# Three tiles' first picks gathered as plain rows and partly added by GpSimd, the last tile finished in halves, the last gains formed earlier, in one transformer layer

## The diff under test

First picks: tiles 0 and 1 (`t < SUMMED`) are gathered as before. For tiles 2, 3 and 4 the first pick is gathered plainly into `first_rows[t]`, parts of `rk_r` that the token buffers held (hence one wait on "xT"). Tile 2's two picks are added by VectorE. Tiles 3 and 4 (`t >= ADDED`) are added by GpSimd, two adds each behind all of its gathers; VectorE waits for `s_added` there. Last tile: its product is formed in two halves of 512 columns, each with a store of its own. Last scales: the scale of the gain of expert 15 stands on ScalarE ahead of that expert's gate exponentials, and VectorE adds the other part of the gains of experts 14 and 15 ahead of the last gate. The counts of `s_yout` and `s_ydma` are raised to `NT + 1` for a round.

```diff
@@ sync engine, load_experts
-                for t in range(NT):
-                    sp.wait_ge(s_yout, r * NT + t + 1)
+                for t in range(NT - 1):
+                    sp.wait_ge(s_yout, r * (NT + 1) + t + 1)
                     sp.dma_start(y_prompt[0] if t == 0 else y_sample[0, (t - 1) * P:t * P, :], acc[:, t]).then_inc(s_ydma, 16)
+                for h in range(2):
+                    hs = slice(h * 512, (h + 1) * 512)
+                    sp.wait_ge(s_yout, r * (NT + 1) + NT + h)
+                    sp.dma_start(y_sample[0, (NT - 2) * P:(NT - 1) * P, hs], acc[:, NT - 1, hs]).then_inc(s_ydma, 16)
@@ GpSimd, gather_rows
                 for t in range(NT):
                     if t == NT - 1:
                         wait_filled(pool, "ug", i)
-                    pool.indirect_dma_start(out=x1[:, t], out_offset=None, in_=ys_dram,
-                                            in_offset=bass.IndirectOffsetOnAxis(ap=pos[:, t:t + 1], axis=0),
-                                            compute_op=ALU.add).then_inc(s_yg[t], 16)
+                    first = bass.IndirectOffsetOnAxis(ap=pos[:, t:t + 1], axis=0)
+                    if t < SUMMED:
+                        pool.indirect_dma_start(out=x1[:, t], out_offset=None, in_=ys_dram, in_offset=first, compute_op=ALU.add).then_inc(s_yg[t], 16)
+                    else:
+                        if t == SUMMED:
+                            wait_filled(pool, "xT", i, 1)
+                        pool.indirect_dma_start(out=first_rows[t], out_offset=None, in_=ys_dram, in_offset=first).then_inc(s_yg[t], 16)
                     pool.indirect_dma_start(out=second_rows[t], ...).then_inc(s_yg[t], 16)
+                for t in range(ADDED, NT):
+                    pool.wait_ge(s_yg[t], 32 * (r + 1))
+                    own(pool.tensor_tensor(x1[:, t], x1[:, t], first_rows[t], ALU.add))
+                    tell(pool.tensor_tensor(x1[:, t], x1[:, t], second_rows[t], ALU.add), s_added)
@@ ScalarE, expert_copies
+                def slot_gain(e):
+                    i = r * NE + e
+                    if i >= 2:
+                        act.wait_ge(s_yrow, i - 1)
+                    if e == 0:
+                        wait_result(act, "sw", r)
+                    tell(A(gain_b[e % 2], ga2b[:, 1], scale=slot_w[:, e:e + 1]), s_gain)
                 for e in range(NE):
                     i = r * NE + e
+                    if e == NE - 1:
+                        slot_gain(e)
...
-                    if i >= 2:
-                        act.wait_ge(s_yrow, i - 1)
-                    if e == 0:
-                        wait_result(act, "sw", r)
-                    tell(A(gain_b[e % 2], ga2b[:, 1], scale=slot_w[:, e:e + 1]), s_gain)
+                    if e < NE - 1:
+                        slot_gain(e)
@@ VectorE, final_rows
-                tell(STT(acc[:, t], x1[:, t], rstd[:, t:t + 1], fg, ALU.mult, ALU.mult), s_yout)
+                for hs in (slice(0, D),) if t < NT - 1 else (slice(0, 512), slice(512, D)):
+                    tell(STT(acc[:, t, hs], x1[:, t, hs], rstd[:, t:t + 1], fg[:, hs], ALU.mult, ALU.mult), s_yout)
@@ VectorE, expert_gates
+                def gain_of(e):
+                    gain = gain_b[e % 2]
+                    dve.wait_ge(s_gain, r * NE + e + 1)
+                    own(STT(gain, ga2b[:, 0], slot_w[:, NE + e:NE + e + 1], gain, ALU.mult, ALU.add))
                 def rows_of(e):
...
-                    dve.wait_ge(s_gain, i + 1)
-                    own(STT(gain, ga2b[:, 0], slot_w[:, NE + e:NE + e + 1], gain, ALU.mult, ALU.add))
+                    if e < LE:
+                        gain_of(e)
...
                 for e in range(NE):
...
+                    if e == NE - 1:
+                        gain_of(LE)
+                        gain_of(NE - 1)
                     dve.wait_ge(s_sg, i + 1)
@@ VectorE, rows_complete
-                    dve.wait_ge(s_yg[t], 32 * (r + 1))
-                    own(TT(x1[:, t], x1[:, t], second_rows[t], ALU.add))
+                    if t < ADDED:
+                        dve.wait_ge(s_yg[t], 32 * (r + 1))
+                        if t >= SUMMED:
+                            own(TT(x1[:, t], x1[:, t], first_rows[t], ALU.add))
+                        own(TT(x1[:, t], x1[:, t], second_rows[t], ALU.add))
+                    else:
+                        dve.wait_ge(s_added, r * (NT - ADDED) + t - ADDED + 1)
```

More of the change, by code:

```diff
@@ L585, in trunk_program @@
         s_finr = sem("final_rstd")
+        s_added = sem("picks_added")
+        SUMMED, ADDED = 2, 3
+        first_rows = {t: rk_r[:, (t - SUMMED) * D:(t - SUMMED + 1) * D] for t in range(SUMMED, NT)}
         s_yout = sem("y_out")
@@ L787, in load_experts @@
                 if r >= 1:
-                    sp.wait_ge(s_ydma, 16 * r * NT)
+                    sp.wait_ge(s_ydma, 16 * r * (NT + 1))
                 for e in range(NE):
@@ L798, in load_experts @@
                     count_known()
-                for t in range(NT):
-                    sp.wait_ge(s_yout, r * NT + t + 1)
+                for t in range(NT - 1):
+                    sp.wait_ge(s_yout, r * (NT + 1) + t + 1)
                     sp.dma_start(y_prompt[0] if t == 0 else y_sample[0, (t - 1) * P:t * P, :], acc[:, t]).then_inc(s_ydma, 16)
+                for h in range(2):
+                    hs = slice(h * 512, (h + 1) * 512)
+                    sp.wait_ge(s_yout, r * (NT + 1) + NT + h)
+                    sp.dma_start(y_sample[0, (NT - 2) * P:(NT - 1) * P, hs], acc[:, NT - 1, hs]).then_inc(s_ydma, 16)
                 if r >= 1:
-                    sp.wait_ge(s_ydma, 16 * (r + 1) * NT)
+                    sp.wait_ge(s_ydma, 16 * (r + 1) * (NT + 1))
             rounds(sp, load_experts)
-            sp.wait_ge(s_ydma, 16 * NT)
+            sp.wait_ge(s_ydma, 16 * (NT + 1))
         @block.gpsimd
@@ L953, in gather_rows @@
                 if r >= 1:
-                    pool.wait_ge(s_yout, r * NT)
+                    pool.wait_ge(s_yout, r * (NT + 1))
                 wait_filled(pool, "ug", LE if r == 0 else i)
@@ L1344, in expert_copies @@
                     if r >= 1:
-                        act.wait_ge(s_yout, (r - 1) * NT + t + 1)
+                        act.wait_ge(s_yout, r * (NT + 1))
                     own(A(junk, x1[:, t], ACT.Square, accum_out=rstd[:, t:t + 1]))
@@ L1957, in final_rows @@
                 if r >= 1:
-                    dve.wait_ge(s_ydma, 16 * r * NT)
-                tell(STT(acc[:, t], x1[:, t], rstd[:, t:t + 1], fg, ALU.mult, ALU.mult), s_yout)
+                    dve.wait_ge(s_ydma, 16 * r * (NT + 1))
+                for hs in (slice(0, D),) if t < NT - 1 else (slice(0, 512), slice(512, D)):
+                    tell(STT(acc[:, t, hs], x1[:, t, hs], rstd[:, t:t + 1], fg[:, hs], ALU.mult, ALU.mult), s_yout)
             def expert_gates(r, count_known):
```

## What the kernel has to compute

```
h   = rmsnorm(x) * (1 + sc1) + sh1
mix = [rwkv7_mixer(h W_in), gla_mixer(h W_in)] W_out
x   = x + ga1 * mix
h2  = rmsnorm(x) * (1 + sc2) + sh2
x   = x + ga2 * hier_moe(h2)
y   = rmsnorm(x) * final_g
```

## Where the time went without the edit

| | |
|---|---|
| median of 3 runs | 933.67 us (932.28 to 936.69) |
| the profiled execution | 932.11 us |
| its span, first to last instruction | 929.6 us |
| granted TensorE clock over the span | 0.975 of full speed |
| busy: TensorE, VectorE, ScalarE, GpSimd | 843.8, 565.2, 331.2, 156.0 us |

### One profiled run, no edit

The page is one execution under the profiler, slowest core; times in us unless marked ns, Lnnn a source line. Parts: engine busy times, 40 slices in busy tenths (PEclk is TensorE's granted clock), DMA queues, the critical chain, the costliest instruction groups (busy, mean ns, idle before and its releaser), DMA issues.

```text
span 929.6 us, 21447 instructions
## 1 busy us (share of the span) xinstructions
PE 843.8 (91%) x8858; PEld 518.1 (56%) x8858; DVE 565.2 (61%) x940; ACT 331.2 (36%) x582; POOL 156.0 (17%) x302
## 2 busy tenths in 40 slices
PE   2899999999999989788888888899995999999995
PEld 0555455556555545677777777645663544444442
DVE  2533046689997889656565665697355344444467
ACT  3231111142034656556666663212310222222213
POOL 7000111113000104422222241010001000000051
PEclk9999999999999998999999999999995999999998
DMA  9923223223253201212121122691244899999856
GB/s 332 345 85 105 91 91 103 91 92 115 70 203 135 91 0 29 41 21 50 31 52 29 36 35 52 208 364 46 84 166 153 281 361 364 368 368 371 310 138 227
DMA packets 121007, 142.54 MB, mean 153 GB/s; under 512 B 50092, under 2 KB 86472, under 8 KB 120520
## 3 DMA queue, kind: packets, MB, share of 16 engines
q1 hardware_dynamic: 112072, 116.65, 38.1%
q0 software_dynamic: 3744, 13.63, 4.8%
q10 hardware_dynamic: 5088, 10.82, 3.1%
HBM read 123.08 MB, written 18.00 MB: 152 GB/s over the span
## 4 chain that ended last, share of the span: by engine, by line
PE 77%; DVE 12%; issue 4%; DMA 3%; ACT 3%; SPq 0%; ACTq 0%; DVEq 0%; POOLq 0%
PE bank L2040 70%; PE bank L2044 7%; DMA region<-in_w_ada_dram 3%; DVE rk_r L1454 2%; DVE region L1454 1%; ACT region L970 1%; DVE rk_r L1455 1%; DVE cl_b L1362 1%; DVE cl_b L1959 1%; DVE region L2029 1%; ACT ada_row_buffers L970 1%; DMA rk_r<-h_rows_dram,slot_tokens 0%; DVE region L2025 0%; ACT w_sb L970 0%; DVE region L2008 0%
## 5 line engine op out<-in xcount | busy, mean ns | idle before, releaser
L2040 PE MATMUL bank<-region 64*64 64x64 f32 (+3 forms) x3900 | 397.9, 297 | 15.4 <-issue 6.3
L2040 PEld LDWEIGHTS bank<-region 64*64 64x64 f32 (+1 forms) x3900 | 231.6, 148 | 168.3 <-issue 158.5
L970 ACT ACTIVATE region<-bank 128x256 f32<-128x256 f32 (+3 forms) x215 | 97.2, 452 | 341.7 <-PE bank L2040 255.1
L2040 PE MATMUL bank<-region,rk_r 128*128 128x512 f32 x176 | 79.8, 607 | 0.8 <-issue 0.8
L2044 PE MATMUL bank<-ident,region 128*128 128x128 f32 (+2 forms) x403 | 61.6, 281 | 14.0 <-DMA region<-in_c_dram 11.1
L2044 PEld LDWEIGHTS bank<-ident,region 128*128 128x128 f32 (+2 forms) x403 | 43.9, 141 | 32.0 <-issue 23.0
L2007 DVE TENSOR_SCALAR region<-region 128x256 f32<-128x256 f32 x16 | 4.7, 294 | 93.3 <-ACT region L970 93.3
L1454 DVE SCALAR_TENSOR_TENSOR rk_r<-region,vec,rk_r 128x512 f32<-128x512 f32 x64 | 50.1, 783 | 9.5 <-ACT rk_r L970 7.3
L2040 PEld LDWEIGHTS bank<-region,rk_r 128*128 128x128 f32 x176 | 33.5, 196 | 39.4 <-issue 38.2
L945 POOL DMA_INDIRECT rk_r<-h_rows_dram,slot_tokens x16 | 15.9, 992 | 227.1 <-PE bank L2044 127.2
L1636 DVE TENSOR_TENSOR region<-bank,region 128x256 f32<-128x256 f32 x60 | 25.5, 424 | 41.0 <-PE bank L2040 39.8
(11 more groups left out here) (283 smaller groups left out, 1130.4 us busy)
## 6 DMA issues: line engine op xcount, KB each, us to landing
region<-in_moe_w_dram SPq DMA_DIRECT2D x38, 1024.0 KB, 10.0
region<-in_w_ada_dram SPq DMA_DIRECT2D x12, 2048.0 KB, 8.6
region<-in_w_in_dram SPq DMA_DIRECT2D x6, 2048.0 KB, 8.5
cl_b<-in_moe_w_dram SPq DMA_DIRECT2D x10, 1024.0 KB, 10.8
expert_rows_dram<-yg_b ACTq DMA_DIRECT2D x14, 512.0 KB, 6.9
region<-late_condition_dram SPq DMA_DIRECT2D x3, 1024.0 KB, 9.3
a_rows_dram<-region SPq DMA_DIRECT2D x20, 128.0 KB, 2.5
region<-inverse_rows_dram SPq DMA_DIRECT2D x20, 128.0 KB, 3.1
```

Source lines behind the costliest of these rows:

```text
L970: return act.activation(out, in_, func, **kw)
L2040: return pe.matmul(out, lhsT, rhs, start=start, stop=stop)
```

## Timing with the edit

The edit hardly moved the run time (+0.33%).

The changed kernel takes 934.97 us (median of 20 runs, 931.29 to 941.07) against 933.70 for the kernel before (20 runs, 929.19 to 937.19): ratio 1.0033, 95% interval 1.0017 to 1.0048. So it is slower, by 3.1 us or 0.33% by this ratio, less than the 0.5% that was taken as distinguishable.

The account below looks back on a forecast made before the run. The last stretch was taken as bound by VectorE's work, not the transfers. Blocking and the rest put the last product 3.6 us later, the halves save 0.65: +2.95 on 933.67 gives 936.6 us, range 932.2 to 938.8.

Parts of the forecast that it names:

- forecast case: GpSimd's adds and VectorE's two-SBUF-input instructions exclude one another: 936.6 us, own range 935.4 to 937.6; chance 0.65 together with C.
- A: Rival: no exclusion that matters, GpSimd's adds fit between VectorE's; 932.9 us; chance 0.2, with anything in between.
- B: Rival: GpSimd's add costs 2.6 us, no start-up overlaps, tile 4 waits for GpSimd; last product +5.0 us, 938.7; chance 0.12.
- C: Rival: halves and gain move don't shorten, small rows store slower; 937.4 us; chance 0.65 together with the forecast case.
- The turns: GpSimd's adds and VectorE's adds and products alternate, first come, first served: 2.22 us, 1.07 and 1.1 exclusive.
- The tail: From ScalarE's last gate exponentials to the end of VectorE's last product, which was forecast 3.6 us later.
- the same within 0.1 us: If tile 3's gathers come a little later, VectorE goes first and the end stays the same within 0.1 us.
- Last scales and gains: Gains of experts 14 and 15 moved into idle time ahead of the last gate: 0.66 us gained at tile 0's product.
- Plain gathers: Three gathers become plain, 1.5 instead of 2.4 us each; last landing 914.1 instead of 916.6, buying nothing by itself.
- The halves: Last tile's store in two halves saves half of 1.3 us of data, 0.65 us; bounds 0 and 0.65.
- The sum: Span 929.6 + 3.6 - 0.65 = 932.6; 2.95 us added to the median 933.67 gives 936.6, +0.32%.

Follow-up runs that it names:

- e7: Changed kernel with the gains of experts 14 and 15 formed where they were before the change: tail 37.11 us, against 35.25 in the changed kernel.
- e12: As e7, but GpSimd's first add also waits for tile 0's product: tail 36.19 us.
- e1: The changed kernel itself, run once more: tail 35.24 us, ratio 1.0012 to the kernel before.
- e2: Changed kernel with GpSimd's adds taken away, VectorE adding all picks of tiles 2, 3 and 4: tail 35.16 us, ratio 1.0036 to the kernel before.
- e3: Changed kernel without plain first picks and GpSimd's adds, only halves and early gains left: tail 31.39 us, ratio 0.9992 to the kernel before.
- e8: Changed kernel with all first picks accumulating as before, GpSimd adding only the second picks of tiles 3 and 4: tail 32.07 us.

## Afterwards

### Why the prediction was right

**Forecast.** 936.6 us, +2.95 us or +0.32%, on the ground that two-input instructions of GpSimd and VectorE exclude one another. Measured: +0.33% (0.17% to 0.48%). As a time, the measured median of 934.97 us lies 1.6 below the forecast and just under the forecast case's own range (935.4 to 937.6), inside the whole one; the forecast started from 933.67, and the two medians differ by only 1.3 us. That the forecast case is the one that happened is read from the traces: A (no exclusion) is out by the 3.25 us adds, B by GpSimd's 2.35 us add in e7 (its 2.6) and by VectorE never waiting for GpSimd's sum in the changed kernel, C by the 0.44 us that the halves save in the store and the 0.7 us of the early gains.

**The turns.** The tail grew by 3.4 us, 3.6 forecast. VectorE's adds of tile 2 were to take 3.3 to 3.4 and took 3.25 each, the products of tiles 1 and 2 were to take 1.8 and took 1.82. The order is first come, first served, as forecast. The prediction also said that the end is "the same within 0.1 us" if VectorE asks first for tile 2's first add. That step missed. e12 has this order, and from the end of tile 0's product to the end of the last product it takes 18.29 us where the changed kernel takes 18.06; VectorE then does wait for GpSimd ahead of tile 4. The other exchange, GpSimd ahead of tile 0's product (e7), moves the end by about 1 us, and the prediction did not consider it.

**Last scales and gains.** 0.66 us at the end of tile 0's product was forecast; from the exponentials that product ends at 17.90 us before and 17.19 after: 0.7. Selection products start at 8.05 instead of 8.68, without a wait. VectorE's first gathered-row add comes 0.36 us sooner after the exponentials, not 0.15, and its stall for a selection product shrinks to 0.45 us, not 0.3; the two cancel, as TensorE sets when that product can be formed.

**Plain gathers.** The term was mis-sized, and that this cost nothing was luck: 1.5 us each were taken from 348 GB/s, and back to back they took 1.25 (410 to 426 GB/s). The 348 was a microsecond in which an accumulating gather still had a part. The last landing came 18.7 us after the exponentials, where 914.1 would be 20.2. Tile 3 was to land at 911.1, as tile 0's product ends; it landed a microsecond sooner, and GpSimd asked 0.38 us after that product had begun (0.67 in e1). Had it landed another 0.4 us sooner, GpSimd would have been first, as in e7, which cost 1.2 us. That VectorE waits for none of these landings was right: e2 and e3 differ by the three adds alone.

**The halves.** Mis-sized: 0.65 us forecast for the store, 0.44 measured (0.31 in this pair of traces). The split product costs 0.26 more than a whole one (0.12 was in the sum).

**The sum.** The tail's 3.4 us are 5.1 of blocking, less 1.3 of adds spared and 0.7 of early gains, plus 0.26 for the split product. +3.4 in the tail, and -0.3 from the last product to the end in this pair of traces, make +3.1, where +3.6 and -0.65 made +2.95. An error of 0.2 us in the tail and one of 0.35 in the store have opposite signs, so that the sum is closer than its terms.

### What to carry to other kernels

Before an add is handed to GpSimd, count what VectorE does with two SBUF inputs in that stretch: here four GpSimd adds of 1024 columns blocked it for 5.1 us to spare it four adds, 5.0 us, so the help was worth nothing (e2), and half of the help was a loss (e8). In the kernel before, the accumulating gathers did one add of two at no cost, because the rows landed some three microseconds ahead of the engine that uses them; as plain gathers they land sooner, which nobody needs, and the add goes back to an engine. And a change of 0.3% is read from a stretch that repeats (here from one instruction to another, 0.01 us apart in two traces), not from spans that scatter by several us.

### What was not expected of the hardware

- A plain indirect gather of 128 rows of 4 KB takes 1.25 us of the DMAs when others follow it, at 410 to 426 GB/s; while an accumulating one runs, it is 217.
- A plain GpSimd gather that is issued during a VectorE instruction with two SBUF inputs takes up to 1.9 us instead of 0.97. It ends 0.80 to 0.86 us after that instruction, so what it loses depends on when it comes: the prediction gave the last plain gather 1.82, and in the changed kernel it came 0.86 us into an add and took 1.17 instead of 0.93.
- In strict turns GpSimd's add ends 2.20 us after VectorE's end and VectorE's 1.09 after GpSimd's, where alone they take 2.35 and 1.23: about 0.15 us of each start is hidden behind the other.
